# One exponential per four heads in a chunked scan, with the subtraction moved to TensorE

**Trace summary.** One profiled execution on the slowest core, in us unless ns is written; L12 is line 12 of the kernel. 1 busy time (PEld: TensorE's weight loads), 2 busy tenths in 40 slices (PEclk: granted clock), 3 DMA queues, 4 the chain that ended last, 5 costly groups with the idle time before them and its releaser, 6 DMA issues.

```text
span 1431.6 us, 25297 instructions; the slowest of 8 cores (1418.8 to 1431.6 us)
## 1 busy us (share of the span) xinstructions
PE 1335.1 (93%) x8870; PEld 793.6 (55%) x8870; DVE 856.6 (60%) x1783; ACT 626.0 (44%) x1272; POOL 184.2 (13%) x217
## 2 busy tenths in 40 slices
PE   4899999999998888888999799999999989999996
PEld 2465555666665555544665466666665644444442
DVE  5457885465556666765488987666676266121117
ACT  5568774485445576573454334444343110000004
POOL 0100000000011121120552111111111100000000
PEclk9889999999999999999999999999999999999999
DMA  8955543344131113106468689989996557232326
GB/s 244 183 111 119 125 102 60 60 74 72 36 60 33 30 32 58 30 12 137 104 133 161 133 175 180 201 170 191 198 197 145 119 119 239 59 59 60 66 52 239
DMA packets 72162, 163.94 MB, mean 115 GB/s; under 512 B 4027, under 2 KB 39227, under 8 KB 66789
## 3 DMA queue, kind: packets, MB, share of 16 engines
q0 software_dynamic: 20160, 81.93, 34.4%
q1 hardware_dynamic: 51506, 80.01, 18.4%
q10 hardware_dynamic: 372, 0.38, 0.1%
HBM read 217.44 MB, written 27.32 MB: 171 GB/s over the span
## 4 chain that ended last, share of the span: by engine, by line
PE 73%; DVE 11%; issue 6%; ACT 5%; DMA 4%; DVEq 0%; SPq 0%; POOL 0%; ACTq 0%; POOLq 0%
PE ps L468 47%; PE ps L1320 16%; DMA s_Sf<-scr 2%; DMA ssm_smp<-s_post 2%; DVE s_post L990 2%; ACT s_gi L786 1%; DVE s_post L833 1%; DVE s_post L1064 1%; PE ps L342 1%; DVE s_big L1156 1%; DVE s_gi L848 1%; DVE s_junk L993 1%; PE ps L683 1%; ACT s_Sb L1389 1%; ACT s_gi L301 1%
## 5 line engine op out<-in xcount | busy, mean ns | idle before, releaser
L468 PE MATMUL ps<-s_big,s_Wp 128*128 128x352 bf16 x4992 | 773.3, 316 | 20.8 <-DVE s_tsb L1175 11.2
L468 PEld LDWEIGHTS ps<-s_big,s_Wp 128*128 128x128 bf16 x4992 | 490.6, 99 | 289.3 <-issue 26.6
L535 DVE SCALAR_TENSOR_TENSOR s_big<-s_big,s_cvec 128x1040 f32<-128x1040 f32 (+1 forms) x132 | 173.2, 1312 | 50.4 <-ACT s_big L509 40.9
L447 POOL DMA_DIRECT2D s_Wp<-w_cols x124 | 66.9, 541 | 713.5 <-PE ps L468 675.1
L468 PE MATMUL ps<-s_post,s_Wp 128*128 128x512 bf16 x640 | 145.9, 387 | 2.9 <-DVE s_ss L316 2.6
L990 DVE SCALAR_TENSOR_TENSOR s_post<-s_Sf,s_smp_f,s_post 128x128 f32<-128x128 f32 x256 | 98.3, 384 | 58.0 <-DMA s_Sf<-scr 35.3
L1320 PE MATMUL ps<-s_Wp,s_post 128*128 128x512 bf16 x512 | 111.9, 380 | 0.0
L1320 PE MATMUL ps<-s_Wp,s_gi 128*128 128x512 bf16 x512 | 111.2, 379 | 0.0
L993 DVE SCALAR_TENSOR_TENSOR s_junk<-s_post,s_Sf 128x128 f32<-128x128 f32 x256 | 90.7, 354 | 28.8 <-DVE s_post L990 0.5
L468 PEld LDWEIGHTS ps<-s_post,s_Wp 128*128 128x128 bf16 x640 | 62.8, 100 | 77.5 <-issue 9.2
L1389 ACT ACTIVATE s_Sb<-s_big 128x2048 bf16<-128x2048 f32 x6 | 11.5, 1911 | 198.4 <-DVE s_big L1355 198.4
(11 more groups left out here) (244 smaller groups left out, 1355.8 us busy)
## 6 DMA issues: line engine op xcount, KB each, us to landing
s_Wp<-w_cols POOLq DMA_DIRECT2D x124, 512.0 KB, 7.0
ssm_smp<-s_post SPq DMA_DIRECT2D x16, 1024.0 KB, 9.1
s_Wp<-w_out POOLq DMA_DIRECT2D x7, 2048.0 KB, 13.0
s_gi<-xs SPq DMA_DIRECT2D x12, 1024.0 KB, 7.9
s_Sf<-scr SPq DMA_DIRECT2D x16, 512.0 KB, 13.5
s_big<-xs SPq DMA_DIRECT2D x6, 1024.0 KB, 23.5
y_own<-s_big SPq DMA_DIRECT2D x6, 1024.0 KB, 3.9
s_Sf<-xs SPq DMA_DIRECT2D x2, 1024.0 KB, 11.9
```

Of the source, the lines that this page charges most:

```text
L447: e.dma_start(out=Wp[:, 2048 * s:2048 * (s + 1)], in_=w_cols[col_tile(col)]).then_inc(*d_w[s].dma(j))
L468: ins = e.matmul(bank(bk)[:, 0:c1 - c0], lhsT=Wslot[s][:, kt, :], rhs=src[:, kt, c0:c1], start=(kt == 0), stop=(kt == 15))
L535: e.scalar_tensor_tensor(out=acc[rb][:, lo:hi], in0=raw[rb][:, i + lo:i + hi], scalar=cw(i, ct), in1=acc[rb][:, lo:hi], op0=ALU.mult, op1= ...
```

**Timings so far.**

| what | value |
|---|---|
| median of 3 runs | 1437.91 us (1437.37 to 1444.26) |
| profiled execution | 1433.16 us, span of its slowest core 1431.6 us |
| granted TensorE clock, mean of each core | 0.975 to 0.982 |
| busy, share of the span | TensorE 93%, VectorE 60%, ScalarE 44%, GpSimd 13% |
| busy in the scan, 445 to 656 us (211 us) | TensorE 180.15 us, VectorE 139.93 us, ScalarE 135.69 us |

**Task.**

```python
a_cs = jnp.cumsum(dtf * a.reshape(SSD_GROUPS, r), axis=2)
seg = a_cs[:, :, :, None] - a_cs[:, :, None]          # sum at l minus sum at s
decay = jnp.exp(jnp.where(causal, seg, -jnp.inf))
cb = jnp.einsum('bclgn,bcsgn->bclsg', cf, bf)
m = cb[..., None] * decay
y_diag = jnp.einsum('bclsgr,bcsgrp->bclgrp', m, xdt)
...                                                    # states of the chunks, y_off, gate z, norms
out = jnp.concatenate([y_ssd, y_sc], axis=-1) @ w_out
```

**Modification.** The sum at the token itself is now taken off by a third matmul in the same bank: the stationary operand is the three-part transposed sum of the chunk, and the moving one is a selector of -1 for each of the four heads, each spread over 128 columns. The exponential then has no bias, and one instruction of 512 columns takes the place of four of 128 columns. The selector is filled once at the start by three small ScalarE instructions.

```diff
+        sel_less = sb("sel_less", [96, 32], BF16)
...
                 e.matmul(bank(4 + half), lhsT=sel_block[:, q:q + 1].to_broadcast([96, 128]), rhs=segr[i % 2].rearrange("p r l -> p (r l)"),
                          start=True, stop=False)
+                e.matmul(bank(4 + half).rearrange("p (r l) -> p r l", r=4), lhsT=acsT3[:, i, :],
+                         rhs=sel_less[:, 4 * q:4 * q + 4].unsqueeze(2).to_broadcast([96, 4, 128]), start=False, stop=False)
                 e.matmul(bank(4 + half).rearrange("p (r l) -> p r l", r=4), lhsT=identb[:], rhs=penb[:].unsqueeze(1).to_broadcast([128, 4, 128]),
                          start=False, stop=True).then_inc(*pe_ssd("seg", i, g, half))
...
-                for r in range(4):
-                    h = 8 * g + 4 * half + r
-                    ins = e.activation(out=decT[ab][:, 4 * half + r, :], in_=bank(4 + half)[:, 128 * r:128 * (r + 1)],
-                                       func=AF.Exp, bias=negacs[:, i, h:h + 1])
-                ins.then_inc(*act_ssd("dec", i, g, half))
+                e.activation(out=decT[ab][:, 4 * half:4 * half + 4, :], in_=bank(4 + half).rearrange("p (r l) -> p r l", r=4),
+                             func=AF.Exp).then_inc(*act_ssd("dec", i, g, half))
...
             e.activation(out=penb[:], in_=triU, func=AF.Copy, scale=-30000.0)
+            for k in range(3):
+                e.activation(out=sel_less[32 * k:32 * k + 32, :], in_=identf[32 * k:32 * k + 32, 32 * k:32 * k + 32], func=AF.Copy, scale=-1.0)
```

**Forecast.** TensorE was taken to set the scan's end, with short stops for exponentials in each chunk. Shorter stops less added matmuls gave +1.3 + 0.4 - 2.7, about -1 us: forecast 1436.5 us, within 1430 to 1442.

**Effect.** The edit hardly moved the run time (-0.35%).

The changed kernel takes 1434.39 us in the median of 14 runs, the kernel before 1439.28 us beside it; the ratio is 0.9965 with a 95% interval of 0.9952 to 0.9978. By the ratio that is 5.0 us less (3.2 to 6.9 us by its interval). Ratios, and the means of the granted clock further down, leave out the executions in which the cores of a die ran at a lower clock throughout, such as the one of 1647 us among these 14.

The account below looks back on a forecast made before the run.

Parts of the forecast that it names:

- eight exponentials get about 1.0 us shorter: Eight heads' exponentials on ScalarE go from about 2.2 to 1.13 us, so each TensorE stop shrinks by about 1.0 us.
- the copy it took for the new length: A copy of 512 columns out of PSUM, 0.57 us, taken as one wide exponential's length; two take 1.13 us.
- one more matmul of 512 columns advances the chain by 0.22 us: In TensorE's chain in the scan, one more such matmul moves the next start by 0.22 us; its duration is about 0.38 us.
- The way named to a slower time: Repeated moving operand streams badly: 48 exposed matmuls cost 0.38 us or more each, 18 us; about 1446 us; slower 0.07.
- the first chunk loses 1.3 us, the next four 0.1 us each: First chunk, without such a stop, loses 1.3 us; next four gain 1.0, lose 1.3, one added matmul falling into the stop.
- the last three gain about 0.9 us each: Last three chunks: two shorter stops give 2.0 us, less 1.0 to 1.3 us of added matmuls, about 0.9 us each.
- the first group's two: The two added matmuls in each chunk's first group of heads fall into a wait for VectorE and cost nothing.
- The sum: Over the scan's eight chunks: +1.3 + 0.4 - 2.7, or about -1 us.

**Why the prediction was right in its range and mis-sized in its terms.**

**The main cause.** The exponentials that TensorE waits for became half as long: eight heads took 2.18 us before and 1.08 us after. TensorE's waits for them in the scan fell from 11.3 us to 2.4 us. In the last three chunks, where they stopped TensorE twice, a chunk went from 24.2 to 22.9 us. The price is the third matmul: without it the changed kernel's chunks would take 26.33 in place of 27.57 us early and 22.1 in place of 22.9 us late. With the change in the last three chunks alone a scan without a fall of TensorE's clock was 4.0 us shorter; with the change in the first five alone it was 1.9 us longer. Together that is 2.1 us less, of the 5.0 us measured (3.2 to 6.9).

**Forecast: eight exponentials get about 1.0 us shorter.** Right: 1.1 us. Two things shorten them, fewer instructions and no bias, and the prediction didn't tell them apart. One wide instruction for four narrow ones, with the bias kept, took the eight heads from 2.18 to 1.27 us; the narrow ones kept, with the bias left out, took 1.47 us; both together 1.08 us. The two savings overlap, since each instruction that is left out takes its bias with it, so there is no single share for either. The prediction never priced the bias; it came out this close by luck, because the copy it took for the new length has none; with a bias the wide ones would have saved 0.9 us. The Trainium skill, "ScalarE: Activation LUTs", section "What ACT_TABLE_LOAD costs", states that each operand of one value per partition adds about 93 ns to an activation. The runs here agree: 0.09 us, at 128 and at 512 columns.

**Forecast: one more matmul of 512 columns advances the chain by 0.22 us.** Right: the added ones stand in the chain with 0.21 to 0.22 us each. The way named to a slower time, that the moving operand of one element repeated 128 times streams badly, did not come: the added matmul takes 377 ns, the two others of its bank 380 and 381 ns.

**Forecast: the first chunk loses 1.3 us, the next four 0.1 us each.** Measured, from the second group of a chunk to that of the next: 0.74 us, and 0.15 us each. The sum of 1.7 us was 1.3 us. In the first of these distances the added matmuls took the 1.3 us as forecast (26.28 us without them, 27.57 us with them); but the shorter exponentials, which were to give nothing there, gave 0.55 us (26.83 to 26.28 us), for the distance runs into the second chunk's first group.

**Forecast: the last three gain about 0.9 us each,** as two stops give 2.0 us and the added matmuls take 1.0 to 1.3 us. This term was undersized: they gained 1.36, 1.31 and, in the eighth chunk, 0.39 + 0.42 = 0.8 us. The gain was right: with the third matmul left out a late chunk went from 24.2 to 22.1 us, 2.1 us. The stops went away whole but for 0.5 us in the sixth chunk, and ScalarE, which had ended last between two late chunks, no longer stands in the chain there. The price was too high: with the third matmul put back it is 22.9 us, 0.8 us more. Beside the first group's two, which the prediction counted as free, the last group's two fall into a wait for VectorE (L818) in a late chunk, 3.1 us in the three chunks without them and 1.8 us with them; the prediction had no term for that wait. Four of 0.22 us are left to pay for.

**The sum** is a small difference of two large terms. The stops were to give 10.0 us in all and gave 10.8; the added matmuls were to take 9.0 us, so that 1.0 was left, and took 8.6. Either term is off by less than a tenth, and the difference came out twice as large, 2.1 us.

**What was not in the prediction: the granted clock.** In the profiled execution before, every core fell to 1.2 GHz twice between 640 and 670 us, as TensorE waited at the end of the scan; after, six cores did not and two did once, though the six had more of the low clock at the start of the scan. Over the whole scan, in the mean of eight cores, it was 212.0 us and became 208.7 us, 3.3 us in place of the 2.1 us of undisturbed stretches. Behind the scan one execution of each resolves nothing: from the state transposes to the output projection the cores took 501.8 to 508.9 us before and 500.5 to 512.2 us after.

Over many executions the clock does rise with the change. Its mean over the cores was 0.9822 in 13 runs of the changed kernel (0.9814 to 0.9834) and 0.9783 in 31 of the kernel before (0.9768 to 0.9800), no run of one within the range of the other; these 31 were taken beside the experiments, not beside the 13. With the change in the last three chunks alone it was 0.9805, with the third matmul alone 0.9807, with the single exponential alone 0.9812, with the change in the first five alone 0.9784. So it rose where the stops of the late chunks got shorter, and not in the one kernel where only those of the early chunks did. By an estimate from these figures and a span of 1425 us, a core spends about 11 us less at the lower level, (0.9822 - 0.9783) / 0.5 x 1425; what it saves by that was not measured apart. Nor is it shown how a shorter stop raises the clock, or where: with the change in the last three chunks alone the end of the scan is the changed kernel's code, and the falls were there on all cores.

So the time stayed within 0.5%, as forecast. The forecast of 1.4 us less stands against 5.0 us: about 1.1 us of the difference is the scan's own terms (2.1 in place of about 1), and the rest goes with the clock and with what the runs can't resolve. The range held because it reached about 6 us to either side.

**What to carry to other kernels.**

A bias with one value per partition costs a ScalarE instruction 0.09 us, at 128 columns as at 512: with 128 columns that is about a quarter of its time, so price the operand apart from the number of instructions. A piece of work that is moved onto the busiest engine pays its full time wherever that engine has no stop: here the 2.1 us gained are the 10.78 us that the shorter exponentials alone take off an undisturbed scan, less 8.64 us of matmuls. Look for the chunks in which the helper engine really stops the busy one, and try the change there alone first. By the scan that is worth 4.0 us here in place of 2.1; the kernel's time, at 0.9977 of the one before (0.995 to 1.0004), is too uncertain to show it.

**What the runs showed of the hardware that was not expected.**

- Eight exponentials of 128 columns in a row take 2.18 us with a bias and 1.47 us without; two of 512 columns take 1.27 and 1.08 us.
- A selector operand whose element is repeated 128 times by a stride of zero streams as fast as a full one: 377 ns against 380 and 381 ns for 512 columns.
- TensorE's granted clock, mean of the cores, was 0.9783 in 31 runs of the kernel before and 0.9822 in 13 of the changed one, while single executions differ in where it falls.
- The low clock at the end of the scan came and went between cores that run the same code: with the change in the last three chunks the last stretch took 8.63 us on seven cores and 10.25 us on the one whose clock fell within it.
